# One read of the in-projection weights for two token blocks in a decoder layer

## The edit

In fronts 1, 3 and 5 (`TWICE`) the next two blocks are prepared together: both are normed (`heads(b)`), and each slice of in-projection weights is multiplied with both blocks before the ring moves on; fronts 2, 4 and 6 have no projection stages. The second block has buffers of its own (`later_*`, one half of `bias_t` for its x, `xs` for its hT) and uses `ps_s` as its PSUM banks. The norm for the next block moves from behind the first top-16 to ahead of it, and the projections' stops are spread over rows 97 to 126. The gather rings have eight slots in place of nine. `packed` is gone: weights are read from the input always, two neighbouring 2 KB rows as one piece of 4 KB, which gives contraction rows another order; x, gains and the expert activations' input are permuted to match (`as_given`, `as_read`). Four of a block's pairs (`WHOLE`) are read in 2 KB pieces. In `mix_out` and `cross_out` the transposes of the first half of x now come behind the second half's product. Semaphore waits of VectorE use constants in place of counted registers.

```diff
-U_RING = 9
-V_RING = 9
+U_RING = 8
+V_RING = 8
+WHOLE = [IN_SLICES + n * KT + kt for n in range(2) for kt in (2, 4)]
+TWICE = (1, 3, 5)
+def lane(b):
+    return int(b - 2 in TWICE)
+def nth(b):
+    return sum(lane(n) == lane(b) for n in range(b))
+def heads(b):
+    return (b + 1, b + 2) if b in TWICE else (b + 1,)
+def prepares(b):
+    return b == 0 or b in TWICE
...
-     "next_norm": (93, 99), "next_0": (104, 104, 106, 106), "next_1": (106, 106, 108, 108, 108),
-     "next_2": (112, 121, 121, 121, 121), "next_3": (121, 121, 124, 126, 126), "next_4": (126, 128, 128)},
+     "next_norm": (90, 92, 95), "next_0": (97, 97, 98, 99), "next_1": (100, 101, 102, 103, 104),
+     "next_2": (105, 107, 109, 111, 113), "next_3": (114, 116, 118, 120, 121), "next_4": (122, 124, 126)},
...
+        in_banks = [[ps_p[g][:, :], ps_s[:, g * HALF:(g + 1) * HALF]] for g in range(2)]
-        packed = nc.dram_tensor("packed", (BLOCK_SLICES // 2, P, 2 * HALF), F32, kind="Internal").ap()
...
+        def as_given(t):
+            return t[:, :].rearrange("p (h k q s) -> p h k q s", h=2, k=4, s=2)
+        def as_read(t):
+            return t[:, :].rearrange("p (s k h q) -> p h k q s", h=2, k=4, s=2)
...
             def load_pair(i, n):
                 ge(sp, w_used, n - 2 * W_RING + 2)
-                dst = w_ring[:, slot_of(n), :]
-                if n < MEM_SLICES + BLOCK_SLICES:
-                    dst, src = dst.rearrange("p (s c) -> p s c", s=2), wstream[i:i + 2].rearrange("s p c -> p s c")
+                dst, src = w_ring[:, slot_of(n), :], wstream[i:i + 2]
+                if i - MEM_SLICES in WHOLE:
+                    dst, src = dst.rearrange("p (s c) -> p s c", s=2), src.rearrange("s p c -> p s c")
...
                 else:
-                    src = packed[(i - MEM_SLICES) // 2]
+                    src = src.rearrange("h (q s) c -> (h q) (s c)", s=2)
                 sp.dma_start(dst, src).then_inc(w_landed[slot_of(n)], 16)
-            def pack(first, last):
-                for i in range(first, last):
-                    src = wstream[MEM_SLICES + 2 * i:MEM_SLICES + 2 * i + 2].rearrange("s p c -> p s c")
-                    sp.dma_start(packed[i].rearrange("p (s c) -> p s c", s=2), src)\
-                      .then_inc(first_packed if i < IN_TILES else rest_packed, 16)
...
-            def project(b, g, first, n):
+            def project(blocks, g, first, n):
+                b = blocks[0]
                 for i in range(n):
                     pace.part(i / n)
...
+                    for half in range(2):
+                        w = block_slice(b, 2 * (first + i) + half).rearrange("p (k c) -> p k c", k=4)
+                        for own in blocks:
+                            lhs, dst = (hT[:, :, :], later_hT)[lane(own)], in_banks[g % 2][lane(own)][:, i * P:(i + 1) * P]
                             for k in range(4):
                                 kt = 4 * half + k
+                                sides = (w[:, k, :], lhs[:, kt, :]) if g < 4 else (lhs[:, kt, :], w[:, k, :])
+                                ins = pe.matmul(dst, *sides, start=(kt == 0), stop=(kt == KT - 1), skip_group_check=True)
+                        ins.then_inc(w_used, 1)
...
+            def next_project_4(b):
+                project(heads(b), 4, 15, 2)
+                if b in TWICE:
+                    for g in (3, 4):
+                        pe.wait_ge(proj_out[g][1], nth(b + 2) + 1)
+                    spread_ffn(b)
...
+            def next_norm(b):
+                scale_x(b + 1)
+                pace.part(0.7)
+                gain_in(b + 1)
+                if b in TWICE:
+                    scale_x(b + 2)
+                    pace.part(1)
+                    gain_in(b + 2)
```

More of the change, by code:

```diff
@@ L108, in sums_before, with spans @@
     return b * EXPERTS + j - adds_before(b, j)
-def spans():
-    total, done, out = sum(n for _, n in PIECES), 0, []
-    for name, n in PIECES:
+def spans(norm_early=False):
+    pieces = [piece for piece in PIECES if not (norm_early and piece[0] == "next_norm")]
+    if norm_early:
+        pieces.insert([name for name, _ in pieces].index("top_0"), ("next_norm", 0))
+    total, done, out = sum(n for _, n in pieces), 0, []
+    for name, n in pieces:
         out.append((name, FRONT_END * done / total, FRONT_END * (done + n) / total))
@@ L426, in program @@
         handed = sem("handed")
-        squared, rooted, scaled, turned, hT_made = (sem(n) for n in ("squared", "rooted", "scaled", "turned", "hT_made"))
-        proj_out = [sem(f"proj_out{g}") for g in range(5)]
+        squared, rooted, turned, hT_made = (sem(n) for n in ("squared", "rooted", "turned", "hT_made"))
+        squared_in, scaled, turned_in, hT_in = ([sem(f"{n}{i}") for i in range(2)] for n in (
+            "squared_in", "scaled", "turned_in", "hT_in"))
+        x_early = sem("x_early")
+        proj_out = [[sem(f"proj_out{g}_{i}") for i in range(2)] for g in range(5)]
         lat_sq, lat_sum, lat_n = sem("lat_sq"), sem("lat_sum"), sem("lat_n")
@@ L482, in bc, with in_halves @@
             return ap.broadcast_to(shape)
+        def as_given(t):
+            return t[:, :].rearrange("p (h k q s) -> p h k q s", h=2, k=4, s=2)
+        def as_read(t):
+            return t[:, :].rearrange("p (s k h q) -> p h k q s", h=2, k=4, s=2)
         def col(name, i=0, n=1):
             return cols[:, COL[name] + i:COL[name] + i + n]
+        in_at, rest_at, at = {0: 0}, {0: MEM_SLICES}, MEM_SLICES + BLOCK_SLICES
+        for n in range(1, NB):
+            if prepares(n - 1):
+                for later in heads(n - 1):
+                    in_at[later] = at
+                at += IN_SLICES
+            rest_at[n] = at - IN_SLICES
+            at += BLOCK_SLICES - IN_SLICES
         def place(b, i):
-            if isinstance(b, int) and b == 0 and i < IN_SLICES:
-                return i
-            return b * BLOCK_SLICES + (MEM_SLICES + i)
+            return (in_at if i < IN_SLICES else rest_at)[b] + i
         def products(b, i):
-            return i if isinstance(b, int) and b == 0 and i <= IN_SLICES else b * BLOCK_SLICES + (MEM_SLICES + i)
+            return (in_at if i <= IN_SLICES else rest_at)[b] + i
         def slot_of(n):
             return n // 2 % W_RING
+        def in_halves(n):
+            return IN_SLICES + 2 * KT <= n < IN_SLICES + MEM_SLICES
         def landings(n):
-            return n // 2 // W_RING + 1
+            return sum(2 if in_halves(m) else 1 for m in range(n // 2 % W_RING * 2, n + 1, 2 * W_RING))
         class Pace:
@@ L533, in run @@
             def run(self, front, b):
-                for name, self.first, self.last in spans():
+                for name, self.first, self.last in spans(self.bp is not None):
                     if name in front:
@@ L546, in counter, with stages @@
             return reg
-        def stages(front, last=False):
-            return {n: f for n, f in front.items() if n not in FIRST_STAGES and not (last and n in NEXT_STAGES)}
+        def stages(front, b):
+            return {n: f for n, f in front.items() if n not in FIRST_STAGES and not (n in NEXT_STAGES and not prepares(b))}
         def row_of(bp, p, lag):
@@ L684, in load_bias @@
                     ge(sp, bias_used, b * (DIFF_H + 1) + max(turn - 1, 0))
+                if turn == 0 and b - 1 in TWICE:
+                    sp.wait_ge(scaled[1], nth(b + 1) + 1)
                 keys_n = P * (key_tiles(b) if turn else mask_tiles[0])
@@ L757, in _ @@
             mask_tiles = [2]
-            def first_next(b):
-                sp.wait_ge(first_packed, 16 * IN_TILES)
-                front_loads(1, 0, per_tile * 3)
             pace = Pace(None, opening)
-            pace.run(front | {"cross_scores": lambda b: pack(MEM_SLICES, MEM_SLICES + CROSS_PACKS),
-                              "top_0": lambda b: pack(MEM_SLICES + CROSS_PACKS, BLOCK_SLICES // 2), "next_0": first_next}, 0)
+            pace.run(front, 0)
             pace = Pace(None)
             front["latents"] = lambda b: load_bias(b, 0)
-            sp.wait_ge(rest_packed, 16 * (BLOCK_SLICES // 2 - IN_TILES))
             for first, last, wide[0] in LOOPS:
@@ L771, in _ @@
                     front["cross_q"] = lambda b: front_loads(b, per_tile * 25, per_tile * 33)
+                only = {} if prepares(first) or first == NB - 1 else {"next_4": only_ahead}
                 with sp.Fori(first, last) as b:
-                    pace.run(stages(front, last=first == NB - 1), b)
+                    pace.run(stages(front, first) | only, b)
             sp.wait_ge(fin_stored, 16 * NB)
@@ L1044, in later_norm @@
             def later_norm(b):
-                spread_ffn(b)
+                if b == 0:
+                    spread_ffn(b)
                 turn_scaled(b + 1)
+                if b in TWICE:
+                    pace.part(0.9)
+                    pe.wait_ge(k_out, 2 * b + 2)
+                    turn_in(b + 2)
+            def next_project_4(b):
```

(173 more changed lines are left out.)

251 lines of the change are left out of this document (144 added, 107 removed), and 26 rows, old and new, of tables (SCALAR_STOPS, VECTOR_STOPS).

## The program it belongs to

```python
x = x + mixer(rmsnorm(x, norm_mix))        # h @ w_in -> MLA heads | RG-LRU channels | differential attention, @ w_out
x = x + cross_attention(rmsnorm(x, norm_cross), rmsnorm(mem, norm_mem))
x = x + peer_ffn(rmsnorm(x, norm_ffn))     # product keys choose 8 x 16 of 16384 experts for each token
x = rmsnorm(x, norm_final)

def peer_ffn_block(xt, et, gt):            # et: 128 expert numbers of each token, gt: their gates
    act = gelu(einsum('td,thkd->thk', xt, u[et]))
    return einsum('thk,thkd->td', gt * act, v[et])
```

## Baseline

| | |
|---|---|
| time, median of 3 | 3467.62 us (3466.5 to 3468.25) |
| profiled execution, time / span | 3470.18 us / 3468.3 us |
| PE busy | 2919.7 us (84%) |
| VectorE (DVE) busy | 2349.9 us (68%) |
| GpSimd (POOL) busy | 2002.4 us (58%) |
| ScalarE (ACT) busy | 830.5 us (24%) |
| chain that ended last | PE 34%, DMA 34%, DVE 15%, POOL 7%, issue 6%, ACT 3% |

### One profiled run, no edit

The page is one execution under the profiler, slowest core; times in us unless marked ns, Lnnn a source line. Parts: engine busy times, 40 slices in busy tenths (PEclk is TensorE's granted clock), DMA queues, the critical chain, the costliest instruction groups (busy, mean ns, idle before and its releaser), DMA issues.

```text
span 3468.3 us, 34871 instructions
## 1 busy us (share of the span) xinstructions
PE 2919.7 (84%) x10984; PEld 1654.9 (48%) x10984; DVE 2349.9 (68%) x5894; ACT 830.5 (24%) x1979; POOL 2002.4 (58%) x2085
## 2 busy tenths in 40 slices
PE   7876898888888899888987899888998889976675
PEld 6565455544554455444554446544564445522222
DVE  6229746886578755887567865787648866596555
ACT  3111411132111422134211432114221242211110
POOL 1004755676565765666556655666556555577775
PEclk9988999999999999999999999999999999999998
DMA  7888999999999999999999999999999999999998
GB/s 271 296 268 312 408 409 409 408 409 409 409 406 408 395 410 407 408 400 390 403 409 408 406 364 409 409 409 391 357 409 409 409 357 349 396 407 410 409 409 349
DMA packets 386973, 1345.10 MB, mean 388 GB/s; under 512 B 41763, under 2 KB 44835, under 8 KB 386149
## 3 DMA queue, kind: packets, MB, share of 16 engines
q0 software_dynamic: 294912, 1073.87, 78.5%
q1 hardware_dynamic: 90724, 264.79, 20.2%
q10 hardware_dynamic: 1152, 4.19, 0.3%
HBM read 1332.99 MB, written 35.39 MB: 395 GB/s over the span
## 4 chain that ended last, share of the span: by engine, by line
PE 34%; DMA 34%; DVE 15%; POOL 7%; issue 6%; ACT 3%; SPq 0%; DVEq 0%; POOLq 0%; ACTq 0%
DMA rows<-in_peer_u,ids_u 17%; PE ps_sum L1270 16%; DMA rows<-in_peer_v,ids_v 9%; PE ps_p L1002 5%; DMA rows<-in_peer_v,ids_u 4%; POOL rows L827 4%; DVE rows L2067 4%; POOL rows L813 4%; PE ps_s L1184 3%; DMA w_ring<-packed 2%; PE ps_s L1120 2%; PE ps_p L1127 2%; DVE feat_b L1950 1%; DVE feat_b L1946 1%; PE ps_p L1103 1%
## 5 line engine op out<-in xcount | busy, mean ns | idle before, releaser
L1270 PE MATMUL ps_sum<-rows,diag 128*128 128x512 f32 x3548 | 1715.5, 625 | 267.3 <-DMA rows<-in_peer_v,ids_v 138.5
L2067 DVE CUSTOM_DVE_ANT_0 rows<-h_cur,rows 128x1024 f32<-128x1024 f32 x1024 | 1227.2, 1221 | 502.2 <-DMA rows<-in_peer_u,ids_u 489.5
L813 POOL DMA_INDIRECT rows<-in_peer_u,ids_u x1024 | 996.2, 973 | 706.7 <-issue 490.0
L1270 PEld LDWEIGHTS ps_sum<-rows,diag 128*128 128x128 f32 x3548 | 672.1, 199 | 1142.4 <-issue 1000.1
L827 POOL DMA_INDIRECT rows<-in_peer_v,ids_v x512 | 496.0, 969 | 443.0 <-PE ps_sum L1270 282.5
L827 POOL DMA_INDIRECT rows<-in_peer_v,ids_u x512 | 495.3, 967 | 265.3 <-PE ps_sum L1270 127.5
L1542 ACT ACTIVATE diag<-ident,acts 128x128 f32<-128x128 f32 x887 | 324.5, 394 | 1027.8 <-PE ps_sum L1270 726.1
L1002 PE MATMUL ps_p<-hT,w_ring 128*128 128x128 f32 x2944 | 360.7, 283 | 30.4 <-DMA w_ring<-packed 18.0
L1002 PEld LDWEIGHTS ps_p<-hT,w_ring 128*128 128x128 f32 x2944 | 355.2, 199 | 62.6 <-issue 42.0
L2089 DVE SCALAR_TENSOR_TENSOR x_cur<-rows,acts,x_cur 128x1024 f32<-128x1024 f32 x137 | 175.7, 1283 | 7.4 <-DMA rows<-in_peer_v,ids_v 7.4
L1849 DVE CUSTOM_DVE_ANT_0 e<-ps_s,bias_t 128x256 f32<-128x256 f32 (+6 forms) x96 | 74.2, 773 | 149.9 <-PE ps_s L1120 57.8
(11 more groups left out here) (290 smaller groups left out, 2430.3 us busy)
## 6 DMA issues: line engine op xcount, KB each, us to landing
w_ring<-packed SPq DMA_DIRECT2D x343, 512.0 KB, 7.7
w_ring<-in_wstream SPq DMA_DIRECT2D x65, 512.0 KB, 4.8
packed<-in_wstream SPq DMA_DIRECT2D x49, 512.0 KB, 8.4
rows<-in_peer_u,ids_u POOLq DMA_INDIRECT x1024, 15.2
rows<-in_peer_v,ids_u POOLq DMA_INDIRECT x512, 13.0
rows<-in_peer_v,ids_v POOLq DMA_INDIRECT x512, 19.0
bias_rows<-rows SPq DMA_DIRECT2D x5, 1024.0 KB, 12.9
bias_t<-in_x SPq DMA_DIRECT2D x8, 512.0 KB, 8.1
```

The source lines that it names most:

```text
L813: pool.indirect_dma_start(u_rows[:, slot, :], None, peer_u, bass.IndirectOffsetOnAxis(ap=ids_u[:, j:j + 1], axis=0)).then_inc(u_landed[slo ...
L1270: ins = pe.matmul(ps_sum[:, c * 512:(c + 1) * 512], diag[:, n % 4, :], v_rows[:, slot, c * 512:(c + 1) * 512], start=(j == 0), stop=(n == ...
L2067: dve.tensor_tensor_reduce(row, h_cur[:, :], row, 1.0, 0.0, ALU.mult, ALU.add, dots[:, p:p + 1]).then_inc(u_used, 1)
```

## A guess before measuring

It took DMA as the bound over most of the span, TensorE in two places per block. Sum: -3 x 18 + 3 x 10 - 25 + 8 = -41, some 3427 us; predicted 3428 us, between 3392 and 3466.

## On the chip

The kernel now needs 0.77% less time.

The changed kernel takes 3444.36 us (median; 3439.37 to 3448.22) against 3467.93 us in the same session: a ratio of 0.9923, 95% interval 0.9911 to 0.9936. That is 0.77%, or some 24 to 27 us. The forecast was 3428 us.

A forecast was written before the change was run, and what follows sets the result against it.

The forecast's parts named there:

- Its shared read: Blocks 2, 4 and 6: three in-projection weight reads, 26.7 MB, removed; 65 us of DMA, 18 us kept in each block.
- what two projections in one front cost: Blocks 1, 3 and 5: 143 us of TensorE work against 125, of which 10 us stand in each.
- its opening: Block 0's opening: 49 packing copies, 25.7 MB, removed; 63 us at 409 GB/s, of which 25 us counted as gain.
- the rings: Gather rings: one slot less on each side deepens the attention dips, costing about 8 us in all.
- a busy VectorE keeps the time from being used: Relieved blocks 2, 4 and 6: VectorE, busy 106.22 of 125 us, keeps 4 of the 22 us from being used.
- The DMA rate drops only in attention: Attention stretch, 2400 to 2500 us: DMA drops to 348 GB/s from 409, with TensorE busy 93.13 of 100 us.

## Looking back

### Why the prediction was right, and where its terms were off

The main cause of the outcome: the three in-projection reads that are no longer made are worth 1.19%, 40 to 41 us, and the gather rings, cut from nine to eight slots in the same change, give 15 to 16 us of it back. With the shared read undone in the changed kernel it took 1.0042 of the time before; with it, 0.9923. With the smaller rings as the only change, the kernel before took 1.0047 of its time. Direction, range and main mechanism were right; the forecast gain was 40 us, and 24 to 27 us were measured.

That the forecast came so near was in part luck. Its shared read, less what two projections in one front cost, was 24 us and measured 40; its opening was 25 us and measured 5 to 9. The two errors, 16 us one way and 16 to 20 the other, cancel. What is left of the miss are the rings, 7 us too cheap, and the new order of the stages, some 5 us that were not in the sum.

Term by term; the relieved fronts are 2, 4 and 6, which have no projection now, the crowded ones 1, 3 and 5, which have two, and the opening is block 0's front, ahead of the first gathered rows:

- *26.7 MB of weight reads are 65 us of DMA at 409 GB/s, and the relieved fronts keep 18 of their 22 us each, 54 in all.* About right. Between the changed kernel with the shared read undone and the changed kernel itself, fronts 2, 4 and 6 shortened by 50 us. The reason given for the missing part, that a busy VectorE keeps the time from being used, is not what the trace shows: near the ends of fronts 2 and 4 VectorE is busy for 71.81 and 73.46 of 75 us, and the DMA still runs at 409 and 408 GB/s. The relieved fronts also fetch rows that the crowded ones left: GpSimd issued 259 instructions, nearly all of them gathers, in each, where it issued 256 with the shared read undone. Three gathers of 512 KB are 3.8 us at 409 GB/s, an estimate of what is missing in each.
- *A second projection adds 38 us of TensorE work to 104.51 in 125 us, 18 us too much, of which the rings bank some and 10 us stand: 10 us lost per crowded front, 30 in all.* The direction was right, the size was not. With three quarters of the second block's products left out the changed kernel became only 9 us faster, 3 us per front (a ratio of 0.9898 in place of 0.9923; the intervals just meet). By their lengths the crowded fronts lost 6 us to the second projection, and some 17 us if the nine gathers that they left to the next fronts are charged to them (an estimate, at 1.28 us each). The sum set a stretch's busy time beside another's, as if busy times added. They do not: TensorE in the kernel before held waits of 12.1 us for gathers and diagonals ahead of its row sums (the matmuls that add `v` rows) in that stretch, and there the mean row-sum matmul took 632 ns; packed without gaps it took 606 ns. The clock that TensorE was granted was 0.93 in the stretch before and 0.99 in the crowded ones, which can be a part of this; no run parts the two. The two views, TensorE's busiest groups in a stretch of 125 us (busy us, mean ns, idle ahead of them), 2600 to 2725 us before and 1365 to 1490 us after:

```profile
L1270 PE MATMUL ps_sum<-rows,diag 128*128 128x512 f32 x142 | 69.1, 632 | 12.1 <-DMA rows<-in_peer_v,ids_v 9.7 <-ACT diag L1542 2.4
L1002 PE MATMUL ps_p<-hT,w_ring 128*128 128x128 f32 x240 | 29.6, 285 | 2.1 <-DMA w_ring<-packed 2.1
```

```profile
L1354 PE MATMUL ps_sum<-rows,diag 128*128 128x512 f32 x135 | 63.0, 606 | 0.0
L1093 PE MATMUL ps_p<-hT,w_ring 128*128 128x128 f32 x240 | 31.8, 275 | 0.1
L1093 PE MATMUL ps_s<-xs,w_ring 128*128 128x128 f32 x240 | 31.7, 275 | 0.0
```

  In the second view the groups add up to 139 us (with the smaller ones of that answer) in a window of 125 us, in the first to 108 where TensorE was busy for 104.51: by the profile, neighbouring matmuls of different groups overlap, and more so when there are no gaps. The ends of matmuls are modelled in it, so the size of the overlap is rough. The whole second projection came in with 135 row sums done in place of 142, a lag of under two rows (four matmuls each); that the rings cover most of it is argued, not shown.
- *The DMA rate drops only in attention, and one ring slot less deepens that dip, by about 8 us in all.* It cost 15 to 16 us, and the one place where the loss can be seen is another. In front 7 the attention stretch ran at 331 GB/s with nine slots and 332 with eight; but 25 us from 300 us behind the front's start, where the rate was 354 GB/s before the change too, fell to 260. That is some 6 us of DMA time, an estimate, and all five traces with eight slots show 250 to 267 GB/s there. GpSimd, which issues the gathers, waits there for TensorE's row sums to free slots, up to 10.4 us with nine slots and 8.8 with eight; that one slot less leaves the DMA less to move meanwhile fits this, but was not tried apart. Where the other 9 us went is not shown.
- *Without packing the opening gains 25 us.* It gained 10.7 us from one trace to the other (2 to 11 us over eight traces), and putting the copies back into the changed kernel cost 5 us by medians, 9 by ratios. From 80 us on TensorE is busy for 175 to 179 us of the opening's 210 to 220 us with or without the copies, and in both kernels the chain of work that ended last runs mostly over TensorE up to about 240 us and over VectorE's top-16 from there. So the DMA time saved there, at 176 in place of 286 GB/s, is mostly time that nobody waited for.
- *Not in the sum:* the norm ahead of the top-16 with the projection on rows 97 to 126 costs 4 to 5 us alone (1.0013 of the time before), the transposes of both halves of x behind both products cost nothing that can be told (1.0003).

By ratios the separate parts add up: -1.19% shared read, +0.47% rings, -0.26% packing, +0.13% order, +0.03% transposes, which is -0.82% where -0.77% was measured. Each part has an interval of its own, and together they leave some 10 us either way. Within that stays open what the rest costs: the permuted adds, the 2 KB pieces of four pairs per block and the semaphore waits on constants were not run by themselves, and the parts were measured beside different versions of the rest.

### What to carry to other kernels

Buffer slots in front of a saturated DMA queue have a price that can be measured by taking one away: here one slot of nine on each side was 0.47%, 40% of what the shared read brought. DMA bytes are worth their time only in stretches where DMA is the limit; some 26 MB were 40 us in the fronts and 5 to 9 us in an opening that TensorE and VectorE pace. And a stretch that is 84% busy can hold more added work than the busy time leaves: the waits inside it fill up, by the profile neighbouring matmuls overlap, and the granted clock was higher, 0.99 in place of 0.93.

### What the runs showed of the hardware

A large inner stride costs VectorE. The add of half of x to the projection's output has the same 128 x 512 elements in both kernels; in the changed one the x side, which is read and written in place, steps by 2 KB from one element to the next and back (`as_read`), and it took 1074 ns in the median in place of 687. The two answers on that line, before and after (min/median/max ns):

```profile
L1920 DVE TENSOR_TENSOR x_next<-x_next,ps_s x32: 676/687/690, 167.2 to 2988.0; 128x512 f32<-128x512 f32 x32
```

```profile
L2096 DVE TENSOR_TENSOR x_next<-x_next,ps_s x32: 1056/1074/1086, 156.6 to 2958.3; 128x512 f32<-128x512 f32 x32
```

Two copies of x part reading from writing. In the changed kernel each is done in two halves, and the first writes with that step, the second reads with it; the lines are before and after for the one, then for the other:

```profile
L1735 DVE COPY x_next<-bias_t x8: 682/694/695, 8.8 to 2767.8; 128x1024 f32<-128x1024 f32 x8
L1892 DVE COPY x_next<-bias_t x16: 609/639/685, 8.8 to 2738.0; 128x512 f32<-128x512 f32 x16
```

```profile
L2046 DVE COPY x_cur<-x_next x8: 685/691/929, 303.7 to 3161.5; 128x1024 f32<-128x1024 f32 x8
L2225 DVE COPY x_cur<-x_next x16: 411/428/669, 293.4 to 3139.9; 128x512 f32<-128x512 f32 x16
```

Writing, two halves took 1278 ns in place of 694; reading, 856 in place of 691, with the start of a second instruction in both. In the copies most of the price is in the write; for the add no run parts the two. The adds come to 12.4 us more over the 32 of them; whether it reaches the end was not tried. The Trainium skill, SBUF — State Buffer, section "Door 1: The DMA port swizzle", says that consecutive accesses run at full rate only within one 16-byte line of the memory and that each step to another line pays; the ratio of the adds here, 1.56, agrees in direction, and the page has no figure for VectorE with such a step to hold against it.

In these stretches TensorE's granted clock was higher where it had no gaps: 0.99 in the crowded fronts' stretches at 124 of 125 us busy, 0.93 in the stretch with one projection before the change at 104.51 us busy, 0.82 to 0.94 in the relieved ones at 47 of 75 us. These are means of a stretch; 1.00 is the upper of the clock's two levels, 2.4 GHz.
